# Forget sums as extra rows of per-head q and k, and v's first piece ahead of the scores, in a two-layer decoder kernel

### What does this kernel compute?

```python
L = jnp.cumsum(log_f, axis=-1)                     # log_f: log_sigmoid of the forget projection
...
logits = jnp.einsum('bhqd,bhkd->bhqk', q_blk, k).astype(jnp.float32) * scale
logits = logits + L_blk[..., :, None] - L[..., None, :]
logits = jnp.where(k_pos[None, :] <= q_pos[:, None], logits, -jnp.inf)
p = jax.nn.softmax(logits, axis=-1).astype(v.dtype)
return jnp.einsum('bhqk,bhkd->bhqd', p, v)
```

### Which lines change?

The forget sums no longer have products of their own. `kz` holds k per head in 128 rows: a head's own 64 rows hold k, the other 64 rows the forget sums, of which `qz` picks one row with -1. The sum over the tokens is made in bank 4 with 128 rows, `logf` having the heads in columns 0 to 7 and 64 to 71. ScalarE writes `kz` with four copies of k and two of the sums. v's first piece and a modulation reduction stand ahead of the scores. Two constants are no longer made; GpSimd writes the -1 rows into `qz` in each layer. VectorE finishes the second modulation chunk ahead of the maxima. The modulation chunks of the mixers use banks 5, 3, 3, 5 instead of 7, 7, 3, 5. The transposes of the first block wait for the first block's exponentials alone.

```diff
@@ -189,7 +189,6 @@
         ssum = sb("ssum", [P, NT])
         nmean = sb("nmean", [P, NT])
         fz = sb("fz", [P, 4, NT * H])
-        logf = sb("logf", [P, NT, H])
         nmax = sb("nmax", [P, NT, H])
         psums = sb("psums", [P, NT, H])
         rsums = sb("rsums", [P, NT, H])
@@ -219,9 +218,9 @@
 
 
         qz = at(0, 8).rearrange("p (h t) -> p h t", h=H)
-        kT = at(8, 4).rearrange("p (m t) -> p m t", m=AC)
+        kz = at(8, 8).rearrange("p (h t) -> p h t", h=H)
         PT = at(0, 12).rearrange("p (b t) -> p b t", t=P)
-        v_sb = at(12, 4).rearrange("p (i n) -> p i n", i=NT)
+        v_sb = at(16, 4).rearrange("p (i n) -> p i n", i=NT)
         u_sb = at(24, 4).rearrange("p (i n) -> p i n", i=NT)
         s_sb = at(40, 4).rearrange("p (i n) -> p i n", i=NT)
         S0 = at(24, 4).rearrange("p (h k) -> p h k", h=H)
@@ -231,9 +230,8 @@
         wsp_raw = at(36, 4).rearrange("p (g s) -> p g s", g=G)
         sgu = at(40, 4).rearrange("p (i n) -> p i n", i=NT)
         wT = at(44, 4).rearrange("p (g t) -> p g t", g=G)
-        neg_pick = at(48, 4).rearrange("p (h q) -> p h q", h=H)
+        logf = at(48, 1).rearrange("p (i h) -> p i h", i=NT)
         g_v_sb = at(52, 2)
-        LT = at(54, 1)
         tmp = at(20, 8).rearrange("p (i d) -> p i d", i=NT)
         junk = at(56, 2).bitcast(BF16)
         hT = at(16, 8).rearrange("p (k t) -> p k t", k=KC)
@@ -444,7 +442,7 @@
                 return 4 + n % 2 if key in dense_ada[:2] else 2 * (n % 2)
             for chunks in mixer_ada:
                 if key in chunks:
-                    return (7, 7, 3, 5)[chunks.index(key)]
+                    return (5, 3, 3, 5)[chunks.index(key)]
             if key in out_ada:
                 return 2 + out_ada.index(key)
             return (4, 5, 6, 7)[n]
@@ -686,11 +684,17 @@
                     act.wait_ge(wT_ps, 2 * L + n + 1)
                     act.activation(wT[:, 4 * n:4 * n + 4, :], bank(S_FIRST + n).rearrange("p (a t) -> p a t", t=P), ACT.Copy).then_inc(wT_ready, 1)
                 products_done(act, ("in", L, "k", 1))
-                act.activation(kT, bank(K_FIRST, 2).rearrange("p (a t) -> p a t", a=AC), ACT.Copy).then_inc(k_ready, 1)
+                for m in range(2):
+                    src = bank(K_FIRST + m).rearrange("p (a t) -> p a t", a=2)
+                    for r in range(2):
+                        a = act.activation(kz[64 * r:64 * r + 64, 4 * m + r:4 * m + r + 3:2, :], src[64 * r:64 * r + 64], ACT.Copy)
+                a.then_inc(k_ready, 1)
+                act.wait_ge(L_ps, L + 1)
+                for r in range(2):
+                    other = slice(64 * (1 - r), 64 * (2 - r))
+                    a = act.activation(kz[other, r:H:2, :], bank(S_FIRST)[other, 0:T].unsqueeze(1).to_broadcast([64, H // 2, T]), ACT.Copy)
+                a.then_inc(L_ready, 1)
                 advance(("in", L, "v", 1))
-                act.wait_ge(consts, 1)
-                act.wait_ge(L_ps, L + 1)
-                act.activation(LT[0:H, :], bank(6)[0:H, 0:T], ACT.Copy).then_inc(L_ready, 1)
                 advance(("in", L, "u", 0))
 
                 for n, qb in enumerate(BLOCK_ORDER):
@@ -852,10 +856,7 @@
                                     pattern=[[-1, P]], channel_multiplier=1)
             nc.gpsimd.affine_select(out=tri[:, :], in_=ones[:, :], compare_op=ALU.is_ge, fill=0.0, base=0,
                                     pattern=[[1, P]], channel_multiplier=-1)
-            nc.gpsimd.memset(LT, 0.0)
-            link(nc.gpsimd.memset(neg_pick, 0.0))
-            nc.gpsimd.affine_select(out=neg_pick, in_=neg_pick, compare_op=ALU.not_equal, fill=-1.0, base=0,
-                                    pattern=[[-1, H], [0, P]], channel_multiplier=1)
+            link(nc.gpsimd.memset(logf, 0.0))
             nc.gpsimd.tensor_copy(ident_b[:, :], ident[:, :])
             link(nc.gpsimd.memset(future_b[:, :], 0.0))
             nc.gpsimd.affine_select(out=future_b[:, :], in_=future_b[:, :], compare_op=ALU.is_ge, fill=MASKED, base=0,
@@ -878,7 +879,12 @@
                     inverse(L * NR + NORM_MIX, True)
                 if L:
                     pool.wait_ge(pv_ps, 2 * L)
-                nc.gpsimd.memset(qz, 0.0).then_inc(zeros, 1)
+                link(nc.gpsimd.memset(qz, 0.0))
+                for r in range(2):
+                    own = qz[:, r:H:2, :]
+                    a = nc.gpsimd.affine_select(out=own, in_=own, compare_op=ALU.not_equal, fill=-1.0, base=-r - 64 * (1 - r),
+                                                pattern=[[-2, H // 2], [0, T]], channel_multiplier=1)
+                a.then_inc(zeros, 1)
                 pool.wait_ge(gelu_ready, 4 * L + 1)
                 pool.wait_ge(wsp_landed, 16 * (L + 1))
 
@@ -1082,18 +1088,22 @@
                 V.scalar_tensor_tensor(fz[:, 1, :], fz[:, 0, :], -1.0, fz[:, 0, :], ALU.mult, ALU.min).then_inc(z_ready, 1)
                 advance(*chunks[0], 1)
                 dve.wait_ge(lnz_ready, L + 1)
-                V.tensor_tensor(logf[:, :, :].rearrange("p i h -> p (i h)"), fz[:, 2, :], fz[:, 3, :], ALU.subtract).then_inc(logf_ready, 1)
+                dve.wait_ge(consts, 1)
+                for r in range(2):
+                    l = V.tensor_tensor(logf[:, :, 64 * r:64 * r + H], fz[:, 2, :].rearrange("p (i h) -> p i h", i=NT),
+                                        fz[:, 3, :].rearrange("p (i h) -> p i h", i=NT), ALU.subtract)
+                l.then_inc(logf_ready, 1)
                 advance("in", L, "v", 0)
                 advance(*chunks[1], 1)
                 finish(numbers[0] + 1)
                 advance("in", L, "v", 1)
+                finish(numbers[1] + 1)
 
                 for n, qb in enumerate(BLOCK_ORDER):
                     src = bank(0 if qb else S_FIRST, 4 if qb else 2)
                     dve.wait_ge(score_ps, 2 * L + n + 1)
                     V.tensor_reduce(nmax[:, qb, :], src.rearrange("p (h k) -> p h k", h=H), AX_X, ALU.max, negate=True).then_inc(max_ready, 1)
                     if n == 0:
-                        finish(numbers[1] + 1)
                         advance("in", L, "u", 0)
                 advance(*chunks[3], 1)
                 dve.wait_ge(exp_ready, 2 * L + 2)
@@ -1470,41 +1480,38 @@
                     if g % 4 == 3:
                         l.then_inc(wT_ps, 1)
                 heads("k", K_FIRST, 1)
+                pe.wait_ge(wT_ready, 2 * L + 2)
                 ada_reduce()
 
                 pe.wait_ge(logf_ready, L + 1)
-                dst = bank(6)[0:H, 0:P]
+                dst = bank(S_FIRST)[:, 0:P]
                 mm(dst, logf[:, 0, :], tri[:, :], start=True, stop=True)
-                dst = bank(6)[0:H, P:T]
+                dst = bank(S_FIRST)[:, P:T]
                 mm(dst, logf[:, 0, :], ones[:, :], start=True, stop=False)
                 mm(dst, logf[:, 1, :], tri[:, :], start=False, stop=True).then_inc(L_ps, 1)
+                project("v", V_FIRST, 0)
 
                 pe.wait_ge(qk_ready, L + 1)
                 pe.wait_ge(k_ready, L + 1)
-                pe.wait_ge(wT_ready, 2 * L + 2)
+                ada_reduce()
+                pe.wait_ge(L_ready, L + 1)
                 for n, qb in enumerate(BLOCK_ORDER):
                     nk = (qb + 1) * P
                     dst = bank(0 if qb else S_FIRST, 4 if qb else 2)
                     for h in range(H):
                         at0 = h * nk
-                        mm(dst[:, at0:at0 + nk], qz[:, h, qb * P:(qb + 1) * P], kT[:, h // 2, 0:nk], start=at0 % HALF == 0, stop=False, skip_group_check=True)
-                    pe.wait_ge(L_ready, L + 1)
-                    for h in range(H):
-                        at0 = h * nk
-                        mm(dst[:, at0:at0 + nk], neg_pick[:, h, :], LT[:, 0:nk], start=False, stop=False, skip_group_check=True)
+                        if n == 0 and h == H - 2:
+                            pe.wait_ge(ada_done, nada[0])
+                        mm(dst[:, at0:at0 + nk], qz[:, h, qb * P:(qb + 1) * P], kz[:, h, 0:nk], start=at0 % HALF == 0, stop=False, skip_group_check=True)
                         l = mm(dst[:, at0 + nk - P:at0 + nk], ident_b[:, :], future_b[:, :], start=False, stop=True, skip_group_check=True)
                     l.then_inc(score_ps, 1)
-                    if n == 0:
-                        pe.wait_ge(ada_done, nada[0])
-                        ada_reduce()
-
-                pe.wait_ge(ada_done, nada[0])
-                project("v", V_FIRST, 0)
+
                 project("v", V_FIRST, 1)
 
-                pe.wait_ge(exp_ready, 2 * L + 2)
                 for b in range(24):
                     n = b // 4
+                    if b in (0, 16):
+                        pe.wait_ge(exp_ready, 2 * L + 1 + b // 16)
                     src = S1[:, b // 2, (b % 2) * P:(b % 2 + 1) * P] if b < 16 else S0[:, b - 16, :]
                     l = nc.tensor.transpose(bank(n)[:, (b % 4) * P:(b % 4 + 1) * P], src, ident[:, :])
```

### Where does the old version spend its time?

The page is one execution under the profiler, slowest core; times in us unless marked ns, Lnnn a source line. Parts: engine busy times, 40 slices in busy tenths (PEclk is TensorE's granted clock), DMA queues, the critical chain, the costliest instruction groups (busy, mean ns, idle before and its releaser), DMA issues.

```text
span 1507.4 us, 17143 instructions
## 1 busy us (share of the span) xinstructions
PE 1436.9 (95%) x6941; PEld 1205.0 (80%) x6941; DVE 1260.4 (84%) x973; ACT 945.6 (63%) x778; POOL 30.3 (2%) x47
## 2 busy tenths in 40 slices
PE   4899799997999799999999999999999999999995
PEld 3888688886988788888888888888888888888884
DVE  6788887776685788899898899889889889889885
ACT  3554433335554577777777777777777767777773
POOL 2000000001000100000000000000000000000000
PEclk8999899998999799999999999999999999999998
DMA  9986798866483299999999999999999999999991
GB/s 346 321 299 205 261 331 287 295 227 209 144 298 118 84 339 375 372 369 360 377 334 370 365 368 361 383 337 362 358 375 368 363 368 344 364 367 367 363 378 62
DMA packets 211798, 473.79 MB, mean 314 GB/s; under 512 B 10832, under 2 KB 15096, under 8 KB 211712
## 3 DMA queue, kind: packets, MB, share of 16 engines
q1 hardware_dynamic: 205344, 468.83, 86.5%
q10 hardware_dynamic: 6368, 3.79, 0.9%
HBM read 471.54 MB, written 1.05 MB: 314 GB/s over the span
## 4 chain that ended last, share of the span: by engine, by line
PE 90%; DVE 5%; ACT 1%; issue 1%; DMA 1%; POOL 1%; SPq 0%; POOLq 0%; DVEq 0%; ACTq 0%
PE ps L1365 27%; PE ps L1367 27%; PE ps L1366 27%; PE ps L1412 2%; DVE ada_acc L933 2%; DVE w_lo L403 1%; DMA raw<-in_w_in_dram 1%; PE ps L1494 1%; PE ps L1490 1%; POOL rstd L869 1%; PE ps L1635 1%; PE ps L1636 1%; PE ps L1343 1%; PE ps L1621 1%; PE ps L1622 0%
## 5 line engine op out<-in xcount | busy, mean ns | idle before, releaser
L403 DVE TENSOR_TENSOR w_lo<-raw,w_hi 128x2048 fp32r<-128x2048 f32 (+1 forms) x399 | 907.1, 2280 | 119.7 <-ACT w_hi L397 116.7
L397 ACT ACTIVATE w_hi<-raw 128x2048 fp32r<-128x2048 f32 (+1 forms) x399 | 760.3, 1907 | 233.0 <-PE ps L1367 216.2
L1365 PE MATMUL ps<-w_hi,hT_hi 128*128 128x512 f32 (+1 forms) x1248 | 490.3, 393 | 15.1 <-DVE hT_lo L1006 14.3
L1367 PE MATMUL ps<-w_hi,hT_lo 128*128 128x512 f32 (+1 forms) x1248 | 485.8, 389 | 0.0
L1366 PE MATMUL ps<-w_lo,hT_hi 128*128 128x512 f32 (+1 forms) x1248 | 485.7, 389 | 0.0
L1365 PEld LDWEIGHTS ps<-w_hi,hT_hi 128*128 128x128 f32 x1248 | 236.7, 190 | 65.8 <-issue 18.1
L1367 PEld LDWEIGHTS ps<-w_hi,hT_lo 128*128 128x128 f32 x1248 | 236.4, 189 | 49.0
L1366 PEld LDWEIGHTS ps<-w_lo,hT_hi 128*128 128x128 f32 x1248 | 236.9, 190 | 47.1 <-issue 0.2
L1365 PE MATMUL ps<-w_hi,actT_hi 128*128 128x512 f32 x536 | 213.9, 399 | 0.0
L1367 PE MATMUL ps<-w_hi,actT_lo 128*128 128x512 f32 x536 | 209.4, 391 | 0.0
L1366 PE MATMUL ps<-w_lo,actT_hi 128*128 128x512 f32 x536 | 208.8, 389 | 0.0
(11 more groups left out here) (188 smaller groups left out, 834.3 us busy)
## 6 DMA issues: line engine op xcount, KB each, us to landing
raw<-in_w_gate_up_exp_dram SPq DMA_DIRECT2D x224, 1024.0 KB, 7.2
raw<-in_w_down_exp_dram SPq DMA_DIRECT2D x112, 1024.0 KB, 7.0
raw<-in_w_ada_dram SPq DMA_DIRECT2D x48, 1024.0 KB, 5.8
raw<-in_w_in_dram SPq DMA_DIRECT2D x20, 1024.0 KB, 5.6
raw<-in_w_gate_up_dense_dram SPq DMA_DIRECT2D x20, 1024.0 KB, 6.2
raw<-in_w_down_dense_dram SPq DMA_DIRECT2D x11, 1024.0 KB, 4.9
raw<-in_w_out_dram SPq DMA_DIRECT2D x8, 1024.0 KB, 5.3
raw<-in_w_gate_up_dense_dram SPq DMA_DIRECT2D x4, 512.0 KB, 4.5
```

What stands on the lines that cost most here:

```text
L397: act.activation(shaped(w_hi, m % STAGED, key), shaped(raw, slot, key), ACT.Copy).then_inc(hi_ready, 1)
L403: nc.vector.tensor_tensor(shaped(w_lo, m % STAGED, key), shaped(raw, n % RAW, key), shaped(w_hi, m % STAGED, key).bitcast(F32), ALU.subtra ...
L1365: mm(dst, s_hi, m_hi, start=start, stop=False, skip_group_check=True)
L1367: return mm(dst, s_lo, m_hi, start=False, stop=last, skip_group_check=True)
```

### What were the times without the change?

| what | before |
|---|---|
| time, median of 3 runs | 1507.16 us (1503.95 to 1507.20) |
| profiled execution: its own time | 1509.22 us |
| profiled execution: span of the trace | 1507.4 us |
| TensorE products, busy | 1436.9 us (95%), 6941 instructions |
| VectorE, busy | 1260.4 us (84%), 973 instructions |
| ScalarE, busy | 945.6 us (63%), 778 instructions |
| GpSimd, busy | 30.3 us (2%), 47 instructions |
| mean granted TensorE clock | 0.974 |
| DMA | 473.79 MB, mean 314 GB/s |
| chain that ended last, by engine | PE 90%, DVE 5%, ACT 1%, DMA 1% |
| float32 forget products (L1494), busy | 4.4 us (x16, 256 columns) and 2.7 us (x16, 128 columns) in the first layer |

### Faster or slower?

Change in run time: +1.2%.

| | before | after |
|---|---|---|
| time, median | 1507.11 us (4 runs, 1503.95 to 1507.20) | 1523.59 us (4 runs, 1521.83 to 1525.29) |
| ratio, after to before | | 1.0115 (95% interval 1.010 to 1.013) |
| profiled execution: own time, span | 1509.22, 1507.4 us | 1525.29, 1523.5 us |
| mean granted TensorE clock | 0.974 | 0.961 |
| matrix instructions | 6941 | 6877 |

What follows compares the result with a forecast made beforehand. TensorE carries the attention chain, but the prediction took VectorE's fixed order to hold the product with v, leaving the gain as TensorE idle time: 1507.2 + 2 x 0.7 = 1508.6 us, range 1502 to 1515.

Steps and rivals of the forecast that it cites:

- TensorE saves 5.4 us of work per layer: Attention of both layers: folding the forget sums into q and k removes about 5.4 us of TensorE products per layer.
- VectorE's fixed order holds the product with v: Attention: VectorE's maximum waits for the large block, its ordered work follows, so the product with v moves 0.5 to 1.1 us later.
- So the gain ends as TensorE idle time: 1507.2 + 2 x 0.7: Whole kernel: saved TensorE work becomes idle time, each layer ends 0.7 us later, 1508.6 us, likeliest no measurable change.
- The way to a slower end that was named: New 6 us gap lowers the clock; product with v and next piece at half speed some 5 us per layer, 1518.6 us; slower 0.17.
- The row of a product at 0.43 us that stood for the clock: Profile row at 168.26 us, products taking 0.43 us after a stalled stretch, cited for a gap lowering the granted clock.
- ScalarE's extra copies hide under v's first piece: Ahead of the scores: ScalarE's extra copies, about 3 us, are covered by v's first piece (5.5 us).
- the start gains nothing: Kernel start: fewer constants are made, but the chain there runs through a transfer; no size given.

### Why was the prediction wrong, and where it was right?

The main cause of the 16.5 us is TensorE's clock. With v's first piece ahead of the scores TensorE comes to the product with v at 107.2 us and waits 5.8 us for VectorE; the granted clock falls from 1.0 to 0.50 (2.4 to 1.2 GHz), and the reduction (1.83 instead of 0.80 us), the product with v (10.34 instead of 5.4 us) and the first products of u's second piece run at half speed. That is 6.9 us in the chain of the first layer and 7.3 us in that of the second. With that wait filled by unread products, and nothing else different, the kernel took 1508.35 us instead of 1523.59. With VectorE delayed in the kernel before, so that TensorE waited 1.4 us there, and nothing else different, that one took 1522.48 instead of 1505.2. The two runs show the cause from both sides. The Trainium skill, page "TensorE: Matmul & The Clock Gate", section "HAM oscillation — how this bites in real kernels", tells of this pattern for waits on transfers: the wait between two bursts of products puts the clock gate back to half rate, and the next burst starts slow. The trace of the changed kernel agrees, with 0.50 granted from the reduction on.

- That TensorE saves 5.4 us of work per layer: right. The transposes of the weights start 5.0 us earlier.
- That this is no gain because VectorE's fixed order holds the product with v: right, and near in size. The large block of scores was forecast to end at 90.6 us and ended at 90.9; VectorE's copies were forecast to end between 112.7 and 113.3 and ended at 113.0; the reduction moved 0.9 us later against 0.5 to 1.1. With VectorE's copies ahead of half of its sums the wait was gone and the kernel took 1501.94 us.
- "So the gain ends as TensorE idle time: 1507.2 + 2 x 0.7": this step failed. The idle time was counted as free. It has a price at the work behind it, 6.9 and 7.3 us in the two layers, ten times the 0.7 per layer that the sum held.
- The way to a slower end that was named, a lower clock after the new gap, is the one that came, but it was taken as the unlikely case (a chance of 0.17 for any slower end) and priced at 5 us per layer, 1518.6 us in all. The half-speed stretch holds 0.8 + 5.4 us of full-speed work, which nearly doubles, and then the first products of the next piece. With the 14.2 us measured in place of the 10 that sum gives 1522.8 us.
- The row of a product at 0.43 us that stood for the clock came from behind a stall of some 12 us, and said nothing of shorter waits: with 1.4 us of wait ahead of the product with v the clock fell just as far. Nor was it the same in every execution. That stretch, the entry of the first dense part, began at 0.43 us a product in the profiled executions of the kernel before and of the changed one, and at 0.23 us with the wait filled whole and with VectorE delayed in the kernel before.
- That ScalarE's extra copies hide under v's first piece and that the start gains nothing: right. In the changed kernel ScalarE ended them at 83.2 us and the scores started at 86.7, right behind the reduction. With the rows folded but v not moved the scores waited 3.0 us for these copies, and the kernel took 1510.13 us against 1506.2, a ratio of 1.0012 (0.9994 to 1.003). At 72 us the changed kernel is 0.5 us later, not earlier.

Not settled: why the fully filled kernel stays 3.2 us above the kernel before, of which some 1 us can be read in the first layer, and what parts the fast from the slow executions of the fold alone (1503.0 to 1511.9 us). A clock that falls in one layer or in none would fit the latter, but only one of them was profiled. The entry of the first dense part, slow in some executions and not in others, adds to the spread of every kernel: about 13 slow products cost some 2.6 us there (13 x 0.2, an estimate from 0.43 and 0.23 us for one). The profiled execution of the kernel before had it, that of the fully filled one did not.

### What carries over to other kernels?

A wait of TensorE need not be free time even where another engine sets the pace: price it with the work that follows at half speed, above all where narrow products or small reductions stand right behind it, as here. Before products are taken out or moved forward, find the engine that TensorE will then wait for and reorder that one in the same step (here its copies ahead of 6 us of sums turned +16.5 us into -4.3 us). A busy share of 95% to 100% does not show half speed; the granted clock by windows and the duration of one product do.

### What did the runs show of the hardware?

- Between 1.4 and 5.8 us the length of the wait ahead of the product with v hardly mattered. With 5.8 us (the changed kernel), 4.1 us (v moved, nothing folded) and 1.4 us (the kernel before with VectorE delayed) the product with v took 10.3 to 10.5 us; with 0.79 us (the wait filled but for that) it took 9.3 and 9.7; with 0.13 and 0.16 us (folded, v not moved) it was 5.55 in the first layer and 8.84 in the second; with none it was 5.55 in both layers of the kernel before, of the filled one and of the one with VectorE's copies first. A wait of like size at another place did no harm: behind u's second piece of the first layer TensorE of the kernel before waited 0.97 us for VectorE, ahead of 128-column transposes, and the granted clock stayed 1.00 (125 to 130 us). What tells the two places apart no run shows.
- The clock did not fall only in idle time. With 0.79 us of idle time it was still 1.00 from 112 to 114 us, with the reduction at 112.33, and fell among the 64-column products (0.63 from 114 to 116 us), while TensorE was issuing without a gap. It stayed at 0.50 through the rest of them and came back only among the 512-column products behind (0.43 us each from start to start, then 0.23).
- Like stretches came out unlike. The entry of the first dense part, behind a stall of TensorE with only 3.65 us of transposes in it, ran its first products at 0.43 us each in three of the eight profiled executions of this case and at 0.23 us in five.
